# A hybrid decoder layer on one core: weight tiles split in two halves, and seven moves of work around the TensorE stream

### What is the reference?

```python
h = rmsnorm(x, ln1)
(q_a, kvc, kvs, kvw, g_nsa, q_b, f_b, i_b, og_b, g_mrg) = jnp.split(h @ w_in, splits, axis=-1)
o_a = nsa_mixer(...)      # compressed, selected and window attention, 8 heads, softmax each
o_hg, s_fin = hgrn2_chunked(...)               # gated recurrence, 8 heads
mixed = (jax.nn.sigmoid(ga) * (o_a @ w_a) + jax.nn.sigmoid(gb) * (o_hg @ w_b)) @ w_o
x1 = x + rmsnorm(mixed, ln2)
# ffn: u = rmsnorm(x1, ln3) @ w_up ; causal conv of width 3 ; gelu(gt) * a ; @ w_dn
y = x1 + rmsnorm(ffn, ln4)
```

### What was edited?

1. **Two halves.** Both `split` functions work on k tiles 0 to 7 and then 8 to 15, with a count each, so `hi_ready` and `lo_ready` count two for a tile. `gemm` waits at k tile 0 and at k tile 8. The load still waits for both halves. For the branch tiles the first half waits for w_branch_a's load only.
2. **First gate tile at once.** ScalarE takes the last query tile out and scales the queries before it splits tile N_MG + 1. TensorE starts the first merge gate without waiting for them (4 k tiles), then the first scores, then 8 more. The banks of the two sides are exchanged, so that it needs not wait for bank 1.
3. **Scores one head ahead.** TensorE does head h + 1's scores right behind head h's transposes and head h's values after them; VectorE does head h + 1's `scored` before the split and oL. ScalarE scales the next pair's queries right after the exponentials.
4. **Merge end.** The last w_out tile that is split in this stage is split after mH and mL.
5. **Paced residual.** x1 is loaded in four quarters, three w_out tiles apart; the state rows behind them.
6. **Squares on VectorE.** ScalarE writes the squares of all 16 k tiles into `xsq`; VectorE adds them in four halvings and one product sums the rest over the partitions. The second up tile follows the first at a lag of 4 k tiles. The splits of the third and fourth up tiles come between and behind the halvings, ahead of `root_rows`.
7. **Down tiles.** The last split of each part's up tiles comes behind aH and aL. In part three the row transposes are spread behind down tiles 1 to 5.

Cut to its core:

```diff
@@ SyncE, load
-                    sp.wait_ge(lo_ready, n - 1)
+                    sp.wait_ge(lo_ready, (n - 1) * 2)
@@ GpSimd
-            po.dma_start(x1[:], xt_dram.rearrange("p (k t) -> p k t", k=KT)).then_inc(x1_in, 16)
+            for q in range(4):
+                po.wait_ge(used, N_OUT + 2 + 3 * q)
+                po.dma_start(x1[:, 4 * q:4 * q + 4, :], xt_dram.rearrange("p (k t) -> p k t", k=KT)[:, 4 * q:4 * q + 4, :]
+                             ).then_inc(x1_in, 16)
@@ ScalarE, split
+                if not isinstance(n, int) or n >= 2:
+                    act.wait_ge(used, n - 1)
+                act.activation(whi[:, slot, 0:8], raw[:, slot, 0:8], ACT.Copy).then_inc(hi_ready, 1)
                 if ab is not None:
                     act.wait_ge(ab_loaded[slot], ab * 16 + 16)
-                if not isinstance(n, int) or n >= 2:
-                    act.wait_ge(used, n - 1)
-                act.activation(whi[:, slot], raw[:, slot], ACT.Copy).then_inc(hi_ready, 1)
+                act.activation(whi[:, slot, 8:16], raw[:, slot, 8:16], ACT.Copy).then_inc(hi_ready, 1)
@@ ScalarE, evacuate, and ahead of the heads
-                split_after(n)
+                if m < N_A - 1:
+                    split_after(n)
...
             scaled_q(0)
+            split_after(N_MG - 1)
@@ ScalarE, residual
-                if k >= 2:
-                    act.wait_ge(x_add, k - 1)
-                act.activation(sq[:, k % 2, :], x1[:, k, :], ACT.Square).then_inc(x_sq, 1)
+                act.activation(xsq[:, k, :], x1[:, k, :], ACT.Square).then_inc(x_sq, 1)
@@ VectorE, split
-                dve.wait_ge(hi_ready, n + 1)
-                TT(wlo[:, slot], raw[:, slot], whi[:, slot].bitcast(F32), ALU.subtract).then_inc(lo_ready, 1)
+                for w in range(2):
+                    rows = slice(8 * w, 8 * w + 8)
+                    dve.wait_ge(hi_ready, n * 2 + (w + 1))
+                    TT(wlo[:, slot, rows], raw[:, slot, rows], whi[:, slot, rows].bitcast(F32), ALU.subtract
+                       ).then_inc(lo_ready, 1)
@@ VectorE, heads
+            head_scored(0)
+            for h in range(HEADS):
+                for qt in range(2):
+                    weighted(h * 2 + qt, qt * PW, (qt + 1) * P, gate_p[:, qt, 3 * h:3 * h + 3])
+                if h < HEADS - 1:
+                    head_scored(h + 1)
+                gate_step(h % 2, h // 2)
+                head_low(h)
@@ VectorE, residual and first up tiles
+            def square_sum(half):
+
+                dve.wait_ge(x_sq, KT)
+                if half < 8:
+                    dve.wait_ge(x_add, {4: 1, 2: 2, 1: 3}[half])
+                TT(xsq[:, 0:half, :], xsq[:, 0:half, :], xsq[:, half:2 * half, :], ALU.add).then_inc(x_add, 1)
...
+                                square_sum(8)
+                                split_after(n0)
+                                square_sum(4)
+                                square_sum(2)
+                                square_sum(1)
+                                split_after(n0 + 1)
                                 root_rows()
-                                split_after(n0)
@@ VectorE and ScalarE, end of each part's up tiles
-                turns(dve, cnt // 2, turn, V)
+                        if final(j, par, 1):
+                            split_after(n0 + 2 * cnt - 1)
+
+                def final(j, par, s):
+
+                    return isinstance(j, int) and (2 * j + par, s) == (cnt - 1, 1)
+
+                turns(dve, cnt // 2 - 1, turn, V)
+                turn(cnt // 2 - 1)
@@ TensorE, gemm
                 for q, (w, k) in enumerate(tiles):
+                    if w in (0, 8):
+                        pe.wait_ge(lo_ready, n * 2 + (w // 8 + 1))
@@ TensorE, heads
+            for h in range(HEADS):
+                par, m = h % 2, h // 2
+                if h == 0:
+                    merge_gate(par, m, 1)
+                    scores(h)
+                    merge_gate(par, m, 2)
+                else:
+                    head_values(h - 1)
+                    if h == 1:
+                        pe.wait_ge(free[1], N_A // 2)
+                    merge_gate(par, m, 1)
+                    merge_gate(par, m, 2)
+                turned_probs(h, 0)
+                merge_gate(par, m, 3)
+                turned_probs(h, 1)
+                if h < HEADS - 1:
+                    scores(h + 1)
+            head_values(HEADS - 1)
@@ TensorE, first up tiles
                         first(k, k + 1, 0)
-                        if k in EARLY:
-                            first(EARLY.index(k), EARLY.index(k) + 1, 1)
-                        pe.wait_ge(x_sq, k + 1)
-                        product(ps[:, 7, 0:T], c_("mean_d"), sq[:, k % 2, :], start=(k == 0), stop=(k == KT - 1)
-                                ).then_inc(x_add, 1)
-                    first(len(EARLY), KT, 1)
+                        if k >= LAG:
+                            first(k - LAG, k - LAG + 1, 1)
+                    first(KT - LAG, KT, 1)
                     pe.wait_ge(hist_ok, 4)
-                    gemm(n0 + 2, n0 % 2, ps[:, up_bank(1, 0), 0:T], hH, hL, all16)
+                    gemm(n0 + 2, n0 % 2, ps[:, up_bank(1, 0), 0:T], hH, hL, all16[:12], done=False, stop=False)
+                    pe.wait_ge(x_add, 4)
+                    product(ps[:, 7, 0:T], c_("mean_d"), xsq[:, 0, :]).then_inc(mean_ps, 1)
+                    gemm(n0 + 2, n0 % 2, ps[:, up_bank(1, 0), 0:T], hH, hL, all16[12:], start=False)
@@ TensorE, down tiles
-                    pe.wait_ge(a_lo, i0)
-                    for i in range(5):
-                        for q in range(4 * i, min(4 * i + 4, 2 * NSEQ)):
...
+                        if part == 2 and isinstance(j, int) and 0 < 2 * j + u <= 5:
+                            rows_out(2 * j + u - 1)
```

More of the change, by code:

```diff
@@ L1035, in turn @@
                             square(j * 2 + u, u, j)
-                    turns(act, KT // 2 - 1, turn)
+                            if isinstance(j, int) and 0 < 2 * j + u <= 5:
+                                rows_out(2 * j + u - 1)
+                    for j in range(3):
+                        turn(j)
+                    with act.Fori(3, KT // 2 - 1) as j:
+                        turn(j)
                     for u in range(2):
@@ L1392, in turn @@
                     TT(mix[:, v, :], mix[:, v, :], mix2[:, v, :], ALU.add).then_inc(mg_mix, 1)
-                    split(m + (N_AB + 2), (N_AB + v) % 2)
+                    last = isinstance(j, int) and m == KT - 1
+                    if not last:
+                        split(m + (N_AB + 2), (N_AB + v) % 2)
                     dve.wait_ge(mg_hi, m + 1)
@@ L1396, in turn @@
                        ).then_inc(mg_lo, 1)
-            turns(dve, KT // 2, turn, V)
+                    if last:
+                        split(m + (N_AB + 2), (N_AB + v) % 2)
+            turns(dve, KT // 2 - 1, turn, V)
+            turn(KT // 2 - 1)
             V.add(dve.memset(sqs[:], 0.0))
@@ L1681, in merge_gate @@
                     pe.wait_ge(gs_rd[par], m)
-                tiles = (all16, all16[:12], all16[12:])[part]
-                gemm(m * 2 + (n + par), (N_MG + par) % 2, ps[:, 1 + 4 * par if bank is None else bank, 0:T], hH, hL,
-                     tiles, wait=(part < 2), done=(part != 1), start=(part < 2), stop=(part != 1))
+                k0, k1 = ((0, KT), (0, FIRST), (FIRST, SECOND), (SECOND, KT))[part]
+                gemm(m * 2 + (n + par), (N_MG + par) % 2, ps[:, 5 - 4 * par if bank is None else bank, 0:T], hH, hL,
+                     all16[k0:k1], done=(k1 == KT), start=(k0 == 0), stop=(k1 == KT))
@@ new lines, in head_values @@
+            def head_values(h):
+                g = h // HPG
+                if h:
+                    pe.wait_ge(ol_ok, h)
+                for qt in range(2):
+                    pe.wait_ge(pt_ok, h * 2 + (qt + 1))
+                    out = ps[:, 0, qt * P:qt * P + P]
+                    for br, col in enumerate((6 + g, 10 + g)):
+                        for kt in range(qt + 1):
+                            product(out, kvtok[:, kt, col * P:col * P + P], pT[qt][:, br * (qt + 1) + kt, :],
+                                    start=(br == 0 and kt == 0), stop=False)
+                    ins = product(out, cv[0:NCMP, :], pTc[0:NCMP, qt, :], start=False)
+                ins.then_inc(ov_ps, 1)
@@ L1863, in part @@
             def part(n, slot, out, k0, k1):
-                gemm(n, slot, out, hH, hL, all16[k0:k1], wait=(k0 == 0), done=(k1 == KT), start=(k0 == 0),
+                gemm(n, slot, out, hH, hL, all16[k0:k1], done=(k1 == KT), start=(k0 == 0),
                      stop=(k1 == KT))
@@ L2033, in turn @@
                             pe.wait_ge(a_lo, i0)
-                            gemm(n0, n0 % 2, ps[:, 0, 0:T], aH, aL, tiles[-1:], wait=False, start=False)
+                            gemm(n0, n0 % 2, ps[:, 0, 0:T], aH, aL, tiles[-1:], start=False)
                         else:
```

(10 more changed lines are left out.)

163 lines of the change are left out of this document (72 added, 91 removed).

### What does the profiler show before the change?

One profiled execution on the slowest core, in us unless ns is written; L12 is line 12 of the kernel. 1 busy time (PEld: TensorE's weight loads), 2 busy tenths in 40 slices (PEclk: granted clock), 3 DMA queues, 4 the chain that ended last, 5 costly groups with the idle time before them and its releaser, 6 DMA issues.

```text
span 2092.3 us, 34830 instructions
## 1 busy us (share of the span) xinstructions
PE 2000.6 (96%) x13559; PEld 1947.4 (93%) x13559; DVE 1073.8 (51%) x1704; ACT 816.9 (39%) x1094; POOL 142.1 (7%) x215
## 2 busy tenths in 40 slices
PE   5999999998999999999998999999999999999897
PEld 4999988898899999999997999999999999999896
DVE  3322453332466666555337666634666643466565
ACT  5331454332334444443345444322343432344343
POOL 2520200221000000010000000000000000000000
PEclk9999999999999999999998999999999999999998
DMA  7898534667446555677652555555555555555452
GB/s 207 207 272 202 140 101 110 177 169 244 125 124 162 142 137 141 174 202 207 154 151 71 151 154 146 140 155 146 152 150 145 156 141 145 156 142 158 114 141 93
DMA packets 534853, 324.63 MB, mean 155 GB/s; under 512 B 9169, under 2 KB 523650, under 8 KB 534008
## 3 DMA queue, kind: packets, MB, share of 16 engines
q1 hardware_dynamic: 517184, 272.12, 49.2%
q0 software_dynamic: 12304, 45.49, 7.2%
q10 hardware_dynamic: 5288, 5.94, 0.9%
HBM read 305.01 MB, written 22.04 MB: 156 GB/s over the span
## 4 chain that ended last, share of the span: by engine, by line
PE 83%; DVE 7%; ACT 4%; DMA 3%; issue 2%; ACTq 0%; SPq 0%; POOL 0%; DVEq 0%; POOLq 0%
PE ps L1557 75%; PE ps L1548 6%; DVE wlo L1061 2%; ACT whi L624 2%; DMA raw<-in_w_in 2%; DVE orn L1251 1%; DMA raw<-in_w_out 1%; DMA xtok<-in_x_sample 1%; PE ps L1574 0%; DVE prob L1142 0%; DVE nmax L1145 0%; DVE acc L1535 0%; PE ps L1709 0%; DVE prob L1162 0%; DVE acc L1542 0%
## 5 line engine op out<-in xcount | busy, mean ns | idle before, releaser
L1061 DVE TENSOR_TENSOR wlo<-raw,whi 128x2048 fp32r<-128x2048 f32 x252 | 577.6, 2292 | 697.7 <-ACT whi L624 697.7
L1557 PE MATMUL ps<-hH,whi 128*128 128x320 f32 x2752 | 876.9, 319 | 14.6 <-DVE hL L1432 5.6
L1557 PE MATMUL ps<-hL,whi 128*128 128x320 f32 x2752 | 856.0, 311 | 0.0
L1557 PE MATMUL ps<-hH,wlo 128*128 128x320 f32 x2752 | 855.8, 311 | 0.0
L624 ACT ACTIVATE whi<-raw 128x2048 fp32r<-128x2048 f32 x253 | 484.0, 1913 | 643.4 <-PE ps L1557 575.8
L1557 PEld LDWEIGHTS ps<-hH,whi 128*128 128x128 f32 x2752 | 522.7, 190 | 29.0 <-issue 17.1
L1557 PEld LDWEIGHTS ps<-hL,whi 128*128 128x128 f32 x2752 | 523.0, 190 | 2.2 <-issue 0.6
L1557 PEld LDWEIGHTS ps<-hH,wlo 128*128 128x128 f32 x2752 | 521.9, 190 | 0.0
L1557 PE MATMUL ps<-aH,whi 128*128 128x320 f32 x704 | 218.1, 310 | 2.6 <-DVE aL L1500 2.6
L1557 PE MATMUL ps<-aL,whi 128*128 128x320 f32 x704 | 217.6, 309 | 0.0
L1557 PE MATMUL ps<-aH,wlo 128*128 128x320 f32 x704 | 217.5, 309 | 0.0
(11 more groups left out here) (295 smaller groups left out, 1788.6 us busy)
## 6 DMA issues: line engine op xcount, KB each, us to landing
raw<-in_w_up SPq DMA_DIRECT2D x88, 1024.0 KB, 5.7
raw<-in_w_in SPq DMA_DIRECT2D x85, 1024.0 KB, 5.8
raw<-in_w_down SPq DMA_DIRECT2D x32, 1024.0 KB, 5.9
raw<-in_w_out SPq DMA_DIRECT2D x16, 1024.0 KB, 5.9
raw<-in_w_down SPq DMA_DIRECT2D x16, 768.0 KB, 5.0
w_buf<-in_cmp_w SPq DMA_DIRECT2D x32, 256.0 KB, 6.0
raw<-in_w_branch_a SPq DMA_DIRECT2D x16, 512.0 KB, 4.1
raw<-in_w_branch_b SPq DMA_DIRECT2D x16, 512.0 KB, 5.3
```

Source lines behind the costliest of these rows:

```text
L1061: TT(wlo[:, slot], raw[:, slot], whi[:, slot].bitcast(F32), ALU.subtract).then_inc(lo_ready, 1)
L1557: ins = pe.matmul(out, ww[:, slot, w, :], xx[:, k, :], start=(start and q == 0 and p_ == 0), stop=(stop and q == last and p_ == 2), skip_g ...
```

### What were the times without the change?

| | |
|---|---|
| median of 3 runs | 2093.31 us (2088.94 to 2093.9) |
| the profiled execution | 2093.8 us, span 2092.3 us |
| TensorE busy | 2000.6 us, 96% |
| VectorE busy | 1073.8 us, 51% |
| ScalarE busy | 816.9 us, 39% |
| mean granted TensorE clock | 0.98 |

### Faster or slower?

New time over old: 0.9823, so faster.

The changed kernel takes 2054.39 us, the median of 4 runs (2051.45 to 2062.02), beside 2093.59 us for the kernel before (2088.94 to 2093.9). The ratio of the two is 0.9823, 95% interval 0.9803 to 0.9842. The profiled execution took 2051.45 us with a span of 2049.9, 42.4 us less than the span before.

The account below looks back on a forecast made before the run. TensorE, busy 2000.6 of 2092.3 us, was taken as the bound, so only its stops counted. Gains 1.5 + 7.6 + 3.8 + 5.0 + 6.7 - 1.0 + 2.9 + 8.8 = 35.3 from 2093.8 gave 2058.5 us, range 2050 to 2074.

Parts of the forecast that it names:

- first gate tile, to the first transposes: Before head 0, TensorE starts the gate without waiting for scaled queries, then waits 2.3 us for probabilities: gain 1.5 us.
- heads, to the first transposes of the stacks: Heads 1 to 7: scores one head ahead remove TensorE's waits for probabilities and pTc: gain 7.6 us.
- sample stacks, to the first HGRN product: Sample stacks: earlier splits give 1.8 us, fewer clock falls 2.0 (bounds 0 and 4.3): gain 3.8 us.
- HGRN windows: HGRN heads: splits ending 0.7 us earlier remove seven waits for a reciprocal, 0.5 us each: gain 3.5 us.
- turn to the branch tiles, pacing: Two stops at the branch products go, 1.5 us; quartered x copy ends the w_out stall, 6.7 us (bounds 4 and 6.8).
- residual, first up tiles: Residual: squares on VectorE save TensorE products but delay the root and up results: -1.0 us, bounds -3.5 and +3.
- first two turns: First two turns from up to down: without a split in front, aL is in time: gain 2.9 us.
- third turn: Third turn from up to down: aL ready early, row transposes at full clock between down tiles: gain 8.8 us.
- The slack that was put at 1.3 us: Heads: next head's weights ready at 7.6 us after the transposes, TensorE comes for them at 8.9.
- the rival of VectorE as the bound: Heads, HGRN windows: fixed instruction prices make VectorE and ScalarE the bound, refilling half the gains; 2067 us, chance 0.20.
- first half at 1974.9: Third turn: the second down tile's first half is split by 1974.9, leaving TensorE a stop of 1.2 us.
- The clock rival: New stops at 233.5, about 1127, 1145 and 1974 each bring half clock, earlier falls remain: 2064.5 us, chance 0.17.

Follow-up runs that it names:

- the two instructions alone: Kernel before with each split made as two instructions on each engine but one count, so no early start: 2102.55 us, ratio 1.0039.
- The pair of timelines at 394.40 and 395.58: TensorE in the changed kernel with the window-row copy paced (2045.52 us), and with the splits behind the residual also one place earlier (2056.1 us).
- 32 pieces between weight tiles: Changed kernel with the window-row copy (some 4 MB) moved from the sample stacks into pieces between feed-forward weights: 2045.52 us, ratio 0.9768.
- all three pairs of kernels: Window-row copy whole against paced, ratios to kernel before: changed kernel 0.9823, 0.9768; with earlier residual splits 0.9827, 0.9809; kernel before itself, paced 0.9962.

### Why the prediction held, point by point

The forecast was 2058.5 us, in a range of 2050 to 2074; the median is 2054.39. The steps, by the two profiled spans, in finer pieces than the table of stages:

| step | forecast | measured |
|---|---|---|
| start | 0 | -1.0 |
| first gate tile, to the first transposes | 1.5 | 3.7 |
| heads, to the first transposes of the stacks | 7.6 | 8.6 |
| sample stacks, to the first HGRN product | 3.8 | 5.0 |
| HGRN windows | 3.5 | 5.4 |
| turn to the branch tiles, pacing | 1.5 + 6.7 | 8.6 |
| residual, first up tiles | -1.0 | +1.3 |
| first two turns | 2.9 | 2.9 |
| third turn | 8.8 | 8.8 |
| tail | 0 | -0.8 |
| sum (measured: of unrounded steps) | 35.3 | 42.4 |

**Right, mechanism and size.** Heads: the period is 11.46 us (11.6 forecast) and no wait for prob is left behind head 0. TensorE's timeline of the changed kernel, heads 0 to 2, against the earlier trace rows:

```profile
235.65 0.44 PE L1759 MATMUL ps<-cst,prob 128*128 128x128 f32 x2 [0.81 <-DVE prob L1186]
...
247.17 0.38 PE L1759 MATMUL ps<-cst,prob 128*128 128x128 f32 x2
...
258.63 0.38 PE L1759 MATMUL ps<-cst,prob 128*128 128x128 f32 x2
```

The slack that was put at 1.3 us is 1.7: in head 1 the weights of the first query half end at 245.49 us and TensorE comes for them at 247.17. So the rival of VectorE as the bound fell here. Its price is real, though: the two instructions alone cost 8.2 us in the kernel before. The pacing, the turns and the transposes came as worked out; that the turns need the halves was implied in "first half at 1974.9", and not said.

Three numbers of the working are off without harm to the result. The heads' terms as they stand, 4 x 0.5 + 3 x 1.1 + 7 x 0.4, make 8.1 and not 7.9, so the term would be 7.8. The clock rival gives each new stop 1.6 us and then adds 1.0 for each; with 1.6 it ends at 2066.9 and not 2064.5. And "0.15 us more a tile, 38 us over 252 tiles" is 0.07 us and 17 us on VectorE.

**The first gate tile was mis-sized.** The prediction gave TensorE a stop of 2.3 us and took 1.5 us of gain, near the 1.1 of the case in which its clock falls there. TensorE stood 0.81 us. The step that failed is "the first probabilities come at 235.8 as they did". VectorE of the changed kernel there:

```profile
229.87 2.36 DVE L1084 TENSOR_TENSOR wlo<-raw,whi 128x1024 fp32r<-128x1024 f32 x2 [5.74 <-ACT whi L626]
232.14 0.42 DVE L1166 TENSOR_TENSOR prob<-ps,cat 128x256 f32<-128x256 f32 x1
...
234.94 0.65 DVE L1186 TENSOR_SCALAR prob<-prob,wgt 128x128 f32<-128x128 f32 x3
```

This run lies 1.0 us later than the one before by then, so the bias was added at 231.1 of that time (forecast 231.5), but the weights were applied from 233.9 on and not from 235.11, as in the kernel before: behind the first bias VectorE no longer waits for the second half's scores, which came at full clock. TensorE was there at 233.8 (forecast 233.5), and stood so short that the windows behind show no fall:

```profile
233.00:235.00 2.00, 1.84 (x13) 1.57 (x11) 1.93 (x9) 1.55 (x7) 1.63 (x3) 1.00 0.71 181
235.00:237.00 2.00, 1.35 (x10) 1.35 (x11) 1.40 (x7) 1.64 (x8) 2.00 (x4) 1.00 1.16 309
```

**HGRN windows: 1.9 us more,** of which 1.5 is a fall of the clock at their start (0.50 from 533.5 us on) that was in the kernel before and not in this run. That part is luck.

**The residual was mis-sized by 2.3 us.** The last hL ends 3.9 us earlier, counted from the stage's start (27.85 instead of 31.78), where the prediction's 1123.8 means 2.9. From there to the first ue it takes 13.8 us and not 14.8. Together the first ue is late by 1.3 us and not 3.3. The stop I expected "up to 2.7 us" behind it came with 2.24 and a fall of the clock. The experiments say more than this term does: the squares on VectorE are worth nothing (248.6 against 249.5 us of the stage), and the halves alone make the stage 2.4 us shorter.

**Sample stacks: one part right, one a draw.** 5.0 us against 3.8, but kernels with the same code there differ by 5.1 us (193.3 and 198.4). The part called certain, 1.8 us, can be judged by TensorE's waits in the stage: they fall from 19.1 to 17.6 us, 1.5. The part from the clock, put at 2.0, is a draw: 0.50 stands for 17.1 us of the stage instead of 23.9, and kernels with unchanged code there have 14.7 to 27.3. The Trainium skill (TensorE: Matmul & The Clock Gate, Part 1: The HAM clock gate) calls the slow stretch at a kernel's start "run-variable" in its length. The pair of timelines at 394.40 and 395.58 agrees and goes further: in the middle of a kernel even whether the clock falls differs, 1.00 against 0.50. The rival "the clock stays down" is thus not a case beside the forecast but its spread: the runs of the changed kernel go from 2051.45 us with a mean clock of 0.985 to 2062.02 with 0.979.

**Start and tail** moved by 1.0 and 0.8 us. Over the profiles of kernels that differ elsewhere only, TensorE's first product comes between 12.8 and 13.5 us and the tail takes 25.4 to 26.9. Of the tail 0.25 us is the longer DRAIN that goes with three transfers more; for the rest no cause is claimed.

So the total was closer than its terms: the profiled execution is 7 us under the forecast. The first gate tile gives 2.2 of it, the residual 2.3, the heads 1.0 and stacks and HGRN 3.1, most of that by the clock's draw; start and tail take 1.8 back. It is also the fastest of the four runs, and the median, 4.1 us under the forecast, owes part of its closeness to slower draws of the clock.

### What carries over to other kernels?

Halving a tile's preparation pays where the first half lets a consumer start, and makes other reorderings possible: cost it together with the moves that put a split late, since 3.1 of the third turn's 8.8 us come only with both. Count all places at which an engine's work is waited for before calling a price of 0.16 us a tile small. Where a wait is long beside a big copy, move or cut the copy first: 32 pieces between weight tiles did not delay these, and TensorE's waits fell by 7 to 9 us in all three pairs of kernels, though the total moved by 3.8 to 11.5 us as the clock drew. Judge such an edit by the waits of its stage. A stop cured by putting work earlier on a full engine comes back under another name.

### What was not expected of the hardware?

- A satisfied wait between two products is free as far as can be seen: 252 of them, ratio 1.0002 (0.9991 to 1.0013).
- Two halves in a row on VectorE take 2.36 us where each takes 1.22 us, so cutting a 2.29 us instruction in two costs 0.07 us and not 0.15; on ScalarE 0.09 us.
- Equal stops (0.80 and 1.22 us) leave the granted clock at 1.00 in one kernel and 0.50 in another, with the same code around them; two kernels with one stage's code in common differ by 5.1 us there, with 14.7 and 27.3 us of it at 0.50.
- Beside a copy of 3968 KB in one transfer (24.4 us) a weight load of 1024 KB takes 24 us too, and an 8.1 us stop follows; with pieces of 124 KB that land in 2.4 us such loads stay at 5.7 us.
- The tail is 2.9 to 3.0 us longer with the 32 pieces, though the last is issued at 1575 us. 2.6 of it is GpSimd's closing DRAIN: 2.93, 3.18, 5.55 and 5.79 us with 210, 213, 241 and 244 transfers issued.
